# A feed-forward block with seven block products in place of eight, in a fused decoder-layer kernel

**Trace summary.** How to read it: one execution, slowest core, us unless ns; L and a number is a source line. 1 busy time by engine, 2 the same in 40 slices (tenths; PEclk the granted TensorE clock), 3 DMA queues, 4 the chain that set the end, 5 groups by cost and what they waited for, 6 DMA issues and landing times.

```text
span 1829.4 us, 26496 instructions
## 1 busy us (share of the span) xinstructions
PE 1637.2 (89%) x11368; PEld 1359.3 (74%) x11368; DVE 534.0 (29%) x850; ACT 258.8 (14%) x489; POOL 87.1 (5%) x160
## 2 busy tenths in 40 slices
PE   4986799998797889999989985999989999999994
PEld 3874699886564777777668874688878888888883
DVE  4226765337357104334420013011121101010002
ACT  1013201111411013344310110000010000000000
POOL 0000000000000020000013230100000000000000
PEclk9996799998898779999998776999989999999997
DMA  4220010110200356111126544332212222222221
GB/s 152 76 71 23 25 36 5 49 48 27 95 24 30 144 163 112 53 52 52 41 86 210 171 156 119 93 102 75 81 46 81 70 81 70 80 68 74 75 72 47
DMA packets 61399, 143.35 MB, mean 78 GB/s; under 512 B 12529, under 2 KB 32066, under 8 KB 59970
## 3 DMA queue, kind: packets, MB, share of 16 engines
q1 hardware_dynamic: 41042, 97.01, 16.7%
q0 software_dynamic: 14480, 42.02, 7.5%
q10 hardware_dynamic: 5760, 2.62, 0.5%
HBM read 134.11 MB, written 11.65 MB: 80 GB/s over the span
## 4 chain that ended last, share of the span: by engine, by line
PE 86%; DVE 10%; ACT 1%; issue 1%; DMA 1%; POOL 0%; DVEq 0%; ACTq 0%; POOLq 0%
PE PS L239 44%; PE PS L229 12%; PE PS L1628 4%; PE PS L1235 3%; PE PS L1656 2%; PE PS L1714 2%; PE PS L255 1%; PE PS L1380 1%; PE PS L1375 1%; PE PS L1343 1%; PE PS L525 1%; PE PS L537 1%; PE PS L538 1%; PE PS L990 1%; DVE arena L698 1%
## 5 line engine op out<-in xcount | busy, mean ns | idle before, releaser
L239 PE MATMUL PS<-xn,ring 128*128 128x260 f32 x2560 | 569.9, 385 | 4.0 <-DVE arena L826 2.5
L239 PEld LDWEIGHTS PS<-xn,ring 128*128 128x128 f32 x2560 | 490.3, 192 | 80.8 <-DVE arena L826 2.9
L239 PE MATMUL PS<-arena,ring 128*128 128x260 f32 x1088 | 242.1, 385 | 3.0 <-DVE arena L1921 1.6
L229 PE MATMUL PS<-xn,ring 128*128 128x260 f32 x928 | 224.0, 395 | 18.1 <-DVE xn L302 13.0
L239 PEld LDWEIGHTS PS<-arena,ring 128*128 128x128 f32 x1088 | 207.7, 191 | 36.0 <-DVE arena L1921 2.0
L229 PEld LDWEIGHTS PS<-xn,ring 128*128 128x128 f32 x928 | 176.4, 195 | 57.3 <-DVE xn L302 14.5
L1628 PE MATMUL PS<-arena 128*128 128x256 f32 x256 | 71.2, 447 | 2.4 <-DVE arena L1770 2.4
L1628 PEld LDWEIGHTS PS<-arena 128*128 128x128 f32 x256 | 57.8, 229 | 13.6 <-DVE arena L1770 2.7
L1978 DVE TENSOR_TENSOR arena<-PS,arena 128x520 f32<-128x520 f32 x22 | 15.4, 700 | 151.5 <-ACT arena L1970 151.5
L1970 ACT ACTIVATE arena<-PS 128x520 f32<-128x520 f32 x22 | 13.3, 604 | 280.6 <-PE PS L239 280.5
L1981 DVE TENSOR_TENSOR arena<-PS,arena 128x520 f32<-128x520 f32 x22 | 15.4, 700 | 125.0 <-PE PS L239 125.0
(11 more groups left out here) (421 smaller groups left out, 1787.3 us busy)
## 6 DMA issues: line engine op xcount, KB each, us to landing
ring<-in_w SPq DMA_DIRECT2D x133, 512.0 KB, 3.5
arena<-in_pages SPq DMA_DIRECT2D x64, 192.0 KB, 3.6
arena<-in_pages POOLq DMA_DIRECT2D x64, 192.0 KB, 3.8
ring<-in_w SPq DMA_DIRECT2D x24, 256.0 KB, 2.6
arena<-in_x POOLq DMA_DIRECT2D x2, 2080.0 KB, 8.2
o_winp<-in_win POOLq DMA_DIRECT2D x8, 511.0 KB, 17.8
arena<-in_pages_v SPq DMA_DIRECT2D x48, 64.0 KB, 1.9
ring<-in_w SPq DMA_DIRECT2D x8, 384.0 KB, 3.1
```

The lines of the kernel that those rows point to most:

```text
L229: ins = nc.tensor.matmul(PS[:, 2 * bank + half, 0:HALF], weight(g, k), XN[:, k, half * HALF:(half + 1) * HALF], start=k == 0, stop=k == KT ...
L239: ins = nc.tensor.matmul(PS[:, 2 * bank + half, 0:HALF], weight(g, k), src[:, k0 + k, half * HALF:(half + 1) * HALF], start=first and k == ...
```

**Old kernel.**

| what | value |
|---|---|
| median of 3 runs | 1831.93 us (1827.95 to 1836.68) |
| the profiled execution's own time | 1831.07 us |
| its span, first to last instruction | 1829.4 us |
| mean granted TensorE clock | 0.917 of 2.4 GHz |
| feed-forward: first product starts | 1333.90 us |
| last feed-forward product ends (1645.90 + 154.57) | 1800.47 us |

**Task.**

```
h2 = rmsnorm(x, norm2_g)
gte, up = jnp.split(h2 @ lp['w_gate_up'], 2, axis=-1)
x = x + (jax.nn.silu(gte) * up) @ lp['w_down']
...
y_prompt = rmsnorm(xp, final_norm_g)
```

**Modification.** The two feed-forward matrix products are each done by a scheme of Strassen and Winograd. Weights and activations are cut into 2 x 2 blocks, and seven products of blocks and of block sums give what eight products gave. For the up products the blocks of the weights are gate and up by the two halves of the 1024 input features, for the down products two output tiles by even and odd hidden tiles; the activations are cut by the same feature halves and by the two token halves. A tile of the up stage is then 7 products of 4 matmuls; a pair of down tiles is 7 products of 11 matmuls. The weight sums (S1, S2, S4, and the third in the place of A21) and the activation sums (TX, TH) are made by VectorE; partial results are kept in PSUM by products that go on accumulating into a bank after ScalarE or VectorE has copied it. In the up stage ScalarE copies after the first, third, sixth and seventh product (`up_p1`, `up_p5`, `up_p6`, `up_p7` by the names in the code), and its sigmoid waits for `up_c`. In the norm ahead of the up products VectorE writes outputs 0 to 3, then TX1, then outputs 4 to 7, then the weight sums of the first tile and the other TX. After each second tile it makes the four TH sums of 260 columns. The first product of the first down pair reads `H` up to tile 20, the second reads tile 21.

The tensors `xn`, `yr` and `ring` become parts of one tensor `xyr`. The up weights (1024 KB a tile) have three places, of which the first lies over `yr`; the down weights (four blocks of 704 KB a pair) have two sets of places, two blocks of the first set in the arena, others over `xn` and `ring`, which are in use until the up products end. The last norm is written in place (`X2`), and the output leaves from there.

```
         def block_product(dst, w, src, n, first=True):
+            for k in range(n):
+                ins = nc.tensor.matmul(dst, w[:, k, :], src[:, k, :], start=first and k == 0, stop=k == n - 1,
+                                       skip_group_check=not first)
+            return ins
...
         class Ffn:
             def pe(pe):
                 norm_pe(pe, "norm2", SQ2t)
-                first_product(pe, start["up"], 0, "norm2")
                 for i in range(FT):
-                    if i >= 2:
-                        pe.wait_ge(*at("up_sig", i - 2))
-                        pe.wait_ge(*at("h", i - 2))
-                    if i:
-                        product(pe, g, i % 2, XN)
-                    product(pe, g + 1, 2 + i % 2, XN)
+                    pe.wait_ge(*at("up_w", i))
+                    if i >= 2:
+                        pe.wait_ge(*at("up_c", i - 2))
...
+                        ins = block_product(bank(i, 0), A11, X11, 4)
+                    ins.then_inc(*step("pe", "up_p1", i))
...
+                        ins = block_product(bank(i, 2), A12, X21, 4)
+                    ins.then_inc(*step("pe", "up_p2", i))
+                    pe.wait_ge(*at("up_s", i, 1))
...
+                    block_product(bank(i, 1), S1, TX1, 4).then_inc(*step("pe", "up_p5", i))
+                    pe.wait_ge(*at("up_s", i, 2))
+                    pe.wait_ge(*at("up_p1c", i))
...
+                    block_product(bank(i, 0), S2, TX2, 4, first=False).then_inc(*step("pe", "up_p6", i))
...
+                    block_product(bank(i, 3), A22, TX4, 4).then_inc(*step("pe", "up_p4", i))
+                    pe.wait_ge(*at("up_s", i, 3))
+                    pe.wait_ge(*at("up_u2c", i))
...
+                    block_product(bank(i, 0), A21, X12, 4, first=False).then_inc(*step("pe", "up_p7", i))
+                    pe.wait_ge(*at("up_s", i, 4))
+                    pe.wait_ge(*at("up_p5c", i))
+                    block_product(bank(i, 1), S4, X22, 4, first=False).then_inc(*step("pe", "up_p3", i))
-                pe.wait_ge(*at("h", FT - 1))
-                for m in range(8):
...
+                for p in range(4):
...
+                        ins = block_product(bank(p, 0), A11, H11, FH)
+                    ins.then_inc(*step("pe", "down_p1", p))
...
+                    pe.wait_ge(*at("down_s", p, 1))
...
+                    block_product(bank(p, 1), S1, TH1, FH).then_inc(*step("pe", "down_p5", p))
+                    pe.wait_ge(*at("down_s", p, 2))
+                    pe.wait_ge(*at("down_p1c", p))
+                    block_product(bank(p, 0), S2, TH2, FH, first=False).then_inc(*step("pe", "down_p6", p))
+                    block_product(bank(p, 3), A22, TH4, FH).then_inc(*step("pe", "down_p4", p))
+                    pe.wait_ge(*at("down_s", p, 3))
+                    pe.wait_ge(*at("down_u2c", p))
+                    block_product(bank(p, 0), A21, H12, FH, first=False).then_inc(*step("pe", "down_p7", p))
...
             def act(act):
+                    nc.scalar.copy(P1c, bank(i, 0)).then_inc(*step("act", "up_p1c", i))
+                    nc.scalar.copy(P5c, bank(i, 1)).then_inc(*step("act", "up_p5c", i))
+                    nc.scalar.copy(U2c, bank(i, 0)).then_inc(*step("act", "up_u2c", i))
+                    nc.scalar.copy(U3c, bank(i, 0)).then_inc(*step("act", "up_u3c", i))
+                    nc.scalar.activation(SIG, G_, ACT.Sigmoid).then_inc(*step("act", "up_sig", i))
...
             def dve(v):
+                def up_sums(i):
...
+                    nc.vector.tensor_tensor(S1, A21, A22, ALU.add).then_inc(*step("dve", "up_s", i, 1))
+                    v.wait_ge(*so_far("dve"))
+                    nc.vector.tensor_tensor(A21, A11, A21, ALU.subtract).then_inc(*step("dve", "up_s", i, 3))
+                    nc.vector.tensor_tensor(S2, S1, A11, ALU.subtract).then_inc(*step("dve", "up_s", i, 2))
+                    v.wait_ge(*so_far("dve"))
+                    nc.vector.tensor_tensor(S4, A12, S2, ALU.subtract).then_inc(*step("dve", "up_s", i, 4))
...
+                nc.vector.tensor_tensor(TX1, X12, X11, ALU.subtract).then_inc(*step("dve", "tx", 1))
...
+                up_sums(0)
+                nc.vector.tensor_tensor(TX2, X22, TX1, ALU.subtract).then_inc(*step("dve", "tx", 2))
+                v.wait_ge(*so_far("dve"))
+                nc.vector.tensor_tensor(TX4, X21, TX2, ALU.subtract).then_inc(*step("dve", "tx", 4))
+                nc.vector.tensor_tensor(X12, X22, X12, ALU.subtract).then_inc(*step("dve", "tx", 3))
                 for i in range(FT):
+                    nc.vector.tensor_tensor(G_[:, LO], bank(i, 2), P1c, ALU.add).then_inc(*step("dve"))
+                    if i + 1 < FT:
+                        up_sums(i + 1)
+                    v.wait_ge(*at("up_u3c", i))
+                    v.wait_ge(*at("up_p4", i))
+                    nc.vector.tensor_tensor(U_[:, LO], bank(i, 3), U3c, ALU.add).then_inc(*step("dve"))
+                    nc.vector.tensor_tensor(U_[:, HI], P5c, U3c, ALU.add).then_inc(*step("dve"))
+                    v.wait_ge(*at("up_p3", i))
+                    nc.vector.tensor_tensor(G_[:, HI], bank(i, 1), U2c, ALU.add).then_inc(*step("dve", "up_c", i))
...
+                    nc.vector.tensor_tensor(H[:, i, :], G_, U_, ALU.mult).then_inc(*step("dve"))
...
+                    nc.vector.tensor_tensor(H[:, i, :], H[:, i, :], SIG, ALU.mult).then_inc(*step("dve", "h", i))
+                    if i % 2:
...
+                down_sums(0)
+                for p in range(4):
...
+                    nc.vector.tensor_tensor(X2[:, m0, LO], bank(p, 0), X2[:, m0, LO], ALU.add).then_inc(*step("dve", "down_p1c", p))
...
+                    nc.vector.tensor_tensor(X2[:, m1, HI], bank(p, 1), X2[:, m1, HI], ALU.add).then_inc(*step("dve", "down_p5c", p))
+                    if p + 1 < 4:
+                        down_sums(p + 1)
+                    v.wait_ge(*at("down_p6", p))
+                    nc.vector.tensor_tensor(X2[:, m0, HI], bank(p, 0), X2[:, m0, HI], ALU.add).then_inc(*step("dve", "down_u2c", p))
...
         @block.sync
...
+            def up_weights(i):
+                if i >= 3:
+                    sp.wait_ge(*at("up_p3", i - 3))
+                sp.dma_start(UPW[i % 3], io["w_up"][i]).then_inc(*moved("up_w", i, lane=i % 3))
...
             sample_pages()
+            up_weights(0)
             for g in range(start["merge"] + RING, len(PIECES)):
                 weights_in(g)
+            sp.wait_ge(*at("tile", len(PIECES) - 1))
+            for i in range(1, FT):
+                up_weights(i)
+                if i == 4:
+                    down_weights(0, 0)
+                    down_weights(0, 1)
+            sp.wait_ge(*at("up_p3", FT - 1))
+            sp.wait_ge(*at("h", FT - 1))
+            for p in range(2):
+                for j in range(4):
+                    if (p, j) > (0, 1):
+                        down_weights(p, j)
+            for p in range(2, 4):
+                sp.wait_ge(*at("down_p3", p - 2))
+                for j in range(4):
+                    down_weights(p, j)
```

More of the change, by code:

```diff
@@ L168, in build @@
         prm = sb("prm", NPRM)
[L169 to L171 removed]
+        xyr = sb("xyr", KT * TOK + 4 * TOK + RING * 1024)
+        xn = xyr[:, 0:KT * TOK]
+        yr = xyr[:, KT * TOK:12 * TOK]
+        ring = xyr[:, 12 * TOK:12 * TOK + RING * 1024]
         rs = sb("rs", TOK)
@@ new lines, in pe @@
+                    if i == 0:
+                        for k in range(4):
+                            pe.wait_ge(*at("norm2", "out", k))
+                            ins = nc.tensor.matmul(bank(0, 0), A11[:, k, :], X11[:, k, :], start=k == 0, stop=k == 3)
+                    else:
+                        ins = block_product(bank(i, 0), A11, X11, 4)
+                    ins.then_inc(*step("pe", "up_p1", i))
+                    if i == 0:
+                        for k in range(4):
+                            pe.wait_ge(*at("norm2", "out", 4 + k))
+                            ins = nc.tensor.matmul(bank(0, 2), A12[:, k, :], X21[:, k, :], start=k == 0, stop=k == 3)
+                    else:
+                        ins = block_product(bank(i, 2), A12, X21, 4)
@@ L1962, in pe @@
+                pe.wait_ge(*at("normf", "squares"))
+                for half in range(2):
+                    ins = nc.tensor.matmul(PS[:, 6 + half, 0:HALF], C("ones"), SQF[0][:, half * HALF:(half + 1) * HALF], start=True, stop=True)
+                ins.then_inc(*step("pe", "normf", "sum"))
                 pe.wait_ge(*so_far("pe"))
@@ L1966, in act @@
                 for i in range(FT):
-                    act.wait_ge(*at("tile", start["up"] + 2 * i))
-                    if i >= 2:
-                        act.wait_ge(*at("h", i - 2))
-                    nc.scalar.activation(halves(SGF[i % 2]), pair(i % 2), ACT.Sigmoid).then_inc(*step("act", "up_sig", i))
-                squares_act(act, "normf", X2, SQ2t, range(KT), "x3")
```

(45 more changed lines are left out.)

127 lines of the change are left out of this document (110 added, 17 removed).

**Estimate beforehand.** The prediction took the feed-forward to be bound by the number of TensorE matmul passes. Its terms summed to -55.35 us, from 1831.07 to 1775.7, put on the median's level 1776.5 us; range 1771 to 1792.

**After the run.** Change in run time: -3.1%.

The changed kernel takes 1773.34 us (median of 4 runs, 1772.47 to 1774.47) against 1831.51 before: a ratio of 0.969, interval 0.9678 to 0.9701, or 58.2 us less. The forecast was 1776.5 us, with a range of 1771 to 1792.

A forecast was written before the change was run, and what follows sets the result against it.

The forecast's parts named there:

- Passes removed: Up and down products: 924 matmuls for 1056, 264 passes fewer at 0.2192 us each, -57.9 us.
- The steady loop: Up tiles after the start: all waits between products already satisfied, VectorE, ScalarE and weights keeping up, 0 us.
- The link called tightest: Up tile: ScalarE's copy of the sixth product, wanted by the seventh, has 1.1 us of slack behind the fourth product.
- Start: First up tile: TensorE waits for the second x difference, 5.6 us lost against 3.4 before, +2.3 us.
- Between up and down: First down products: the gap for the last h goes, -0.85 us; waits on newly requested down blocks, +0.7 us.
- Tail: Last product to the last norm's sum: an addition, a square, two additions and four handovers, +0.4 us.
- Sum: All terms of the forecast together: -55.35 us, taken from the profiled execution's 1831.07 us.
- Moved and hidden: First up weights queued ahead of the merge's fifth piece, the next two after the last output product: no cost.
- late blocks: Rival: first down blocks arrive at 208 GB/s, +7.8 us on the sum, 1784; chance 0.15 together with half-clock start.
- The start at half clock: Rival: first up tile's gap drops the clock to 1.2 GHz for four products, 1783.5 us; chance 0.15 with late blocks.
- Restarts: Rival: TensorE really waits at each of 182 products, or the loop link lacks cover, 1795 to 1826 us; chance 0.09.
- The clock: Rival: short groups with waits let the clock swing in the up and down loops, 1871 us, slower; chance 0.04.

The follow-up runs named there:

- e3: Changed kernel with the down products put back to eight plain block products on the same blocks, up products still by seven; 1793.53 us, ratio 0.9802.
- e4: Changed kernel with the up products put back to eight plain block products on the same blocks, down products still by seven; 1809.47 us, ratio 0.9886.
- e2: Changed kernel with the fourth product of each up tile put ahead of the sixth, so the seventh directly follows the sixth; 1795.78 us, ratio 0.9806.
- e7: Changed kernel with the first tile's weight sums made during VectorE's wait for the norm's sum and root, TX1 after all eight outputs; 1772.5 us.
- e1: Changed kernel with one more, long satisfied wait ahead of every matmul but the first of each block product; 1775.16 us, ratio 0.9695.
- e6: Changed kernel with twelve more 512-element weight additions on VectorE in each up tile but the first; 1837.59 us, ratio 1.0036.

**Why the prediction was right.**

- *Passes removed, -57.9.* 264 fewer, at the same cadence: from 1350.52 to 1608.26 are 1176 passes, 257.74 / 1176 = 0.2192 us. Shown by e3 and e4 half by half.
- *The steady loop, 0.* No gap in it, as the cadence of its 1176 passes shows. The link called tightest has the slack that was worked out: the copy ends at 1603.58, with a handover 1603.68, and the seventh product starts at 1604.76, 1.1 us. e2 takes its cover away and costs 0.79 us a tile, between the 0.6 without and the 0.87 with a restart.
- *Start, +2.3.* The first tile ends at 1350.52, 17.9 us after the first output, as said; the loss is 5.6 for 3.4. The wait of product 6 in it is 1.27 us for the 1.6 worked out. e7 bears out its cause, the sums ahead of the second x difference: with these made earlier (and TX1 later) there is no gap, and the first tile ends 15.6 us after the first output (1338.94 + 40 x 0.2192 - 1332.06).
- *Between up and down, -0.85 and +0.7.* No gap at 1608.26. The last h is there at 2.1 us, the blocks are asked for at 1610.44, and the first sum starts 6.0 us later, which is 2.6 + 3.4. The two waits came as said, but their sizes did not: 0.42 us for 0.25 and 0.20 for 0.5, and the misses cancel. Over the down stage, from 1608.26 to 1744.16, less the 0.16 us by which a last pass runs on and 308 x 0.4384, 0.7 us are lost.
- *Tail, +0.4.* From 1744.16 to 1746.80 are 2.64 us for 2.44: +0.2. The steps are the four that were named, but the handovers around them are 0.02 to 0.06 us each in the timeline above and not 0.1.
- *Sum, -55.35.* The stage measured -55.65. The profiled execution gained 1 us more outside it: its first norm output came 0.46 us earlier, and the four passes of the last norm's sum took 1.48 us for the 2.09 of the earlier trace rows, at a higher granted clock, 0.73 for 0.50 (windows of the changed kernel, then of the kernel before):

```profile
1746.70:1748.40 1.70, 1.48 (x4) 0.69 (x4) 0.06 (x2) 0.41 (x1) 0.00 (x0) 0.73 0.00 0
```

```profile
1802.80:1805.10 2.30, 2.07 (x4) 1.18 (x4) 0.00 (x1) 0.44 (x1) 0.00 (x0) 0.50 0.00 0
```

The two comparisons of medians, 58.2 and 55.9 us, lie on either side. That the median, 1773.34, lies 3.2 us under the 1776.5 forecast is in part a matter of level: the forecast added 0.86 us to come from a profiled execution to a median (1776.6 by its own terms), and the changed kernel's profiled execution, 1774.47, lies 1.1 above its median.

- *Moved and hidden, 0.* The first norm output of the changed kernel comes no later than before (1332.63 and 1332.54, for 1333.09); with outputs 4.6 us apart between executions, more than that is not shown.

Of the rivals, late blocks did not come: from 1614 to 1622 the block transfers ran at 418 to 431 GB/s, the rate of the large row and not the 208 of the sample stage. One of these windows:

```profile
1618.00:1620.00 2.00, 1.99 (x10) 1.69 (x10) 1.97 (x3) 0.00 (x0) 0.00 (x0) 1.00 1.01 420
```

The start at half clock did not come either: after the 1.27 us gap ahead of product 6 the granted clock is 1.00 (1344.00 to 1346.00). Restarts did not come in the changed kernel, and e1 and e2 show both why and what they would have cost. The clock stayed at 1.00, with banks switched every 1.75 us. The Trainium skill, TensorE: Matmul & The Clock Gate, section "A second HAM failure mode: psum-queue depth-cycling", tells of a bf16 kernel that cycles PSUM banks each iteration and whose short idles between groups make the clock go to and fro. The changed kernel cycles banks but has no such idle, so it does not test this; e2, with a gap of 0.79 us in each tile and a clock of 1.00, does not agree with it, and e6, with gaps of 1.1 to 2.1 us, does in some tiles (below).

**What to carry to other kernels.**

Where one engine's passes bound a stage and their rate does not depend on the other engines, fewer passes come through nearly one to one (here 55.65 of 57.9 us), provided the work that each new dependence waits for is hidden behind a product of other data; count that slack link by link, since the order of seven products alone was worth 19 us here. Vector work added behind such a bound is free up to a point: here 3 us more a tile cost nothing and 9 us cost the whole gain. Nothing between was run; an estimate from e6, whose tile of 15.1 us holds 12 x 0.72 of added work, puts the point near 5.8 us a tile (12.28 - (15.1 - 8.6)). What is then left sits where one stage meets the next, and it may be smaller than the runs can resolve: compare the stage in the profile, not the whole time.

**What the runs showed of the hardware that was not expected.**

In e6 TensorE waits about 2 us ahead of product 6 in each tile, and its clock is not the same after each of these waits. Windows of e6, as above:

```profile
1416.00:1426.00 10.00, 6.87 (x23) 5.06 (x22) 9.62 (x17) 1.55 (x4) 0.00 (x0) 0.83 0.10 42
1426.00:1446.00 20.00, 19.89 (x91) 16.95 (x90) 19.17 (x32) 2.40 (x6) 0.00 (x0) 1.00 0.25 81
...
1500.00:1630.00 130.00, 109.24 (x486) 90.81 (x485) 124.64 (x206) 15.79 (x41) 0.00 (x0) 1.00 0.21 73
```

In the first of these windows part of the time is at 1.2 GHz, while in 130 us with waits of the same kind it stays at 2.4 GHz throughout. Pieces of its timeline:

```profile
1421.54 3.68 PE L1982 MATMUL PS<-arena 128*128 128x260 f32 x8 [2.07 <-ACT arena L2076]
...
1512.19 1.99 PE L1982 MATMUL PS<-arena 128*128 128x260 f32 x8 [2.07 <-ACT arena L2076]
...
1526.49 1.99 PE L1982 MATMUL PS<-arena 128*128 128x260 f32 x8 [1.79 <-ACT arena L2076]
```

After a wait of 2.07 us the same 8 passes took 3.68 us in one place and 1.99 in another, so the length of the wait alone does not decide. Of 21 stretches of one tile each from 1345 to 1662 four have a mean granted clock of 0.89 and the others 1.00. What decides between them was not tried. It cost no time here, since VectorE set the pace: a tile took 15.1 us either way.
